# Thirteen small loads asked for two at a time behind later weight chunks, and a 64-byte buffer in front of the shared ones

## What was changed

The ten "small in" loads, the constants and the two loads of `vec` are no longer asked for ahead of chunk 4. A generator hands them out two at a time, ahead of each chunk from number 7 on (`RAW` is 4), so all thirteen are out by chunk 13; the head gains now come first, and the bias and the output gain later. Ahead of chunk 4 remain the norm gain and the two tiles of `x`. A buffer `line` of 16 floats per partition, which nothing uses, is allocated in front of the shared buffers.

```diff
         og = sb("og", [P, P])
 
+        line = sb("line", [P, 16])
         a1 = ExitStack()
...
+            def small_loads():
+
+                for head, name in enumerate(("moba_q_norm_g", "moba_k_norm_g", "fox_q_norm_g", "fox_k_norm_g",
+                                          "sa_q_gain_2", "sa_k_gain_2", "mem_q_gain_2", "mem_k_gain_2")):
+                    small(hgain[:, head, :], name, "small in")
+                    yield
+                sp.dma_start(cst[:, P:], dram["consts"][:, P:]).then_inc(sem("consts in"), 16)
+                yield
+                small(bf[:, :], "b_forget", "small in")
+                yield
+                small(og[:, :], "hg_out_gain_2", "small in")
+                yield
+                sp.dma_start(vec[0:3 * FT, :], dram["ffn_conv_w"][0].rearrange("a (b p) -> (a b) p", p=P))\
+                  .then_inc(sem("vec in"), 16)
+                yield
+                sp.dma_start(vec[3 * FT:4 * FT, :], dram["ffn_conv_b"][0].rearrange("(b p) -> b p", p=P))\
+                  .then_inc(sem("vec in"), 16)
+                yield
+
+            constants = small_loads()
             for n, c in enumerate(chunks):
...
                     for _ in tokens(x, "x", "x"):
                         pass
-                    small(bf[:, :], "b_forget", "small in")
-                    small(og[:, :], "hg_out_gain_2", "small in")
-                    for head, name in enumerate(("moba_q_norm_g", "moba_k_norm_g", "fox_q_norm_g", "fox_k_norm_g",
-                                              "sa_q_gain_2", "sa_k_gain_2", "mem_q_gain_2", "mem_k_gain_2")):
-                        small(hgain[:, head, :], name, "small in")
-                    sp.dma_start(cst[:, P:], dram["consts"][:, P:]).then_inc(sem("consts in"), 16)
-                    sp.dma_start(vec[0:3 * FT, :], dram["ffn_conv_w"][0].rearrange("a (b p) -> (a b) p", p=P))\
-                       .then_inc(sem("vec in"), 16)
-                    sp.dma_start(vec[3 * FT:4 * FT, :], dram["ffn_conv_b"][0].rearrange("(b p) -> b p", p=P))\
-                       .then_inc(sem("vec in"), 16)
+                if n > RAW + 2:
+                    next(constants, None)
+                    next(constants, None)
```

## The computation

```python
def reference(x, ..., mem_2, ...):
    x = first_block(x, ...)
    return second_block(x, mem_2, ...)

def first_block(x, attn_norm_g, w_in, ...):
    h = rms_norm(x, attn_norm_g[l])
    proj = jnp.einsum('bsd,de->bse', h, w_in[l])          # 1024 x 5128
    ...
    qa = partial_rope(rms_norm(split_heads(qa, N_MOBA_HEADS), moba_q_norm_g[l]), pos)
    ...
    g = causal_depthwise_conv(g, ffn_conv_w[l], ffn_conv_b[l])

def second_block(x, mem, w_in, w_out, w_mem_kv, ...):
    ...
    mem_n = rmsnorm(mem, norm_mem[layer])
    o_mem = mem_mix(mq, mem_n, w_mem_kv[layer], mem_q_gain[layer], mem_k_gain[layer])
    mixed = jnp.concatenate([o_hg, o_sa, o_mem], axis=-1)
    x = x + (mixed @ w_out[layer]).astype(x.dtype)
    h = rmsnorm(x, norm_ffn[layer])
    a, b = jnp.split(h @ w_ffn_in[layer], 2, axis=-1)
    return x + ((jax.nn.silu(a) * b) @ w_ffn_out[layer]).astype(x.dtype)
```

## Where the time went without the edit

| what | value |
|---|---|
| median time of 3 runs | 755.73 us (755.13 to 756.76) |
| time of the profiled execution | 754.33 us |
| its span | 752.5 us |
| granted TensorE clock, mean | 0.997 |
| PE busy | 734.5 us (98%) |
| DVE busy | 524.3 us (70%) |
| ACT busy | 473.1 us (63%) |
| DMA | 128.87 MB, mean 171 GB/s |

### Its profile

How to read it: one execution, slowest core, us unless ns; L and a number is a source line. 1 busy time by engine, 2 the same in 40 slices (tenths; PEclk the granted TensorE clock), 3 DMA queues, 4 the chain that set the end, 5 groups by cost and what they waited for, 6 DMA issues and landing times.

```text
span 752.5 us, 10829 instructions
## 1 busy us (share of the span) xinstructions
PE 734.5 (98%) x3887; PEld 609.1 (81%) x3887; DVE 524.3 (70%) x811; ACT 473.1 (63%) x746; POOL 12.0 (2%) x18
## 2 busy tenths in 40 slices
PE   8899999999999999999999999998799999999998
PEld 5778788887898888888888888766589888888886
DVE  5687586776776778677546478899976765567540
ACT  6676738867357788767526786656756766557420
POOL 0005000000000000000000000000000000000000
PEclk9999999999999999999999999999999999999999
DMA  8785465535357664547656456311157755566630
GB/s 281 267 268 176 135 185 163 155 124 158 120 183 237 224 222 149 185 137 230 210 168 177 147 153 189 107 57 57 34 164 233 243 189 170 170 224 218 208 105 28
DMA packets 70986, 128.87 MB, mean 171 GB/s; under 512 B 5575, under 2 KB 17823, under 8 KB 70944
## 3 DMA queue, kind: packets, MB, share of 16 engines
q1 hardware_dynamic: 70366, 125.91, 52.4%
q10 hardware_dynamic: 578, 2.40, 0.9%
HBM read 127.24 MB, written 1.05 MB: 170 GB/s over the span
## 4 chain that ended last, share of the span: by engine, by line
PE 87%; DMA 4%; DVE 4%; ACT 2%; issue 1%; SPq 1%; DVEq 0%; ACTq 0%
PE acc L601 26%; PE acc L603 26%; PE acc L602 26%; DMA b_raw<-in_w_in 3%; DMA b_x<-in_x 1%; PE banks L740 1%; PE banks L635 1%; PE banks L652 1%; DVE b_wlo L1487 1%; PE banks L917 1%; PE banks L667 1%; PE banks L622 1%; ACT b_whi L1032 1%; PE banks L781 1%; PE banks L681 1%
## 5 line engine op out<-in xcount | busy, mean ns | idle before, releaser
L1487 DVE TENSOR_TENSOR b_wlo<-b_raw,b_whi 128x1024 fp32r<-128x1024 f32 (+3 forms) x244 | 274.5, 1155 | 92.9 <-ACT b_whi L1032 91.8
L1032 ACT ACTIVATE b_whi<-b_raw 128x1024 fp32r<-128x1024 f32 (+3 forms) x244 | 239.4, 1003 | 121.1 <-PE acc L603 47.9
L601 PE MATMUL acc<-b_whi,b_hhi 128*128 128x512 f32 (+4 forms) x528 | 201.6, 382 | 3.2 <-DVE b_wlo L1487 1.6
L603 PE MATMUL acc<-b_wlo,b_hhi 128*128 128x512 f32 (+4 forms) x528 | 196.3, 372 | 0.0
L602 PE MATMUL acc<-b_whi,b_hlo 128*128 128x512 f32 (+4 forms) x528 | 196.1, 371 | 0.0
L601 PEld LDWEIGHTS acc<-b_whi,b_hhi 128*128 128x128 f32 x528 | 99.3, 188 | 23.3 <-DVE b_wlo L1487 3.2
L603 PEld LDWEIGHTS acc<-b_wlo,b_hhi 128*128 128x128 f32 x528 | 99.3, 188 | 15.5
L602 PEld LDWEIGHTS acc<-b_whi,b_hlo 128*128 128x128 f32 x528 | 99.5, 188 | 14.1
L601 PE MATMUL acc<-b_whi,b_ohi 128*128 128x512 f32 (+1 forms) x272 | 105.0, 386 | 0.3 <-DVE b_olo L2034 0.3
L603 PE MATMUL acc<-b_wlo,b_ohi 128*128 128x512 f32 (+1 forms) x272 | 102.8, 378 | 0.0
L602 PE MATMUL acc<-b_whi,b_olo 128*128 128x512 f32 (+1 forms) x272 | 102.6, 377 | 0.0
(11 more groups left out here) (259 smaller groups left out, 747.6 us busy)
## 6 DMA issues: line engine op xcount, KB each, us to landing
b_raw<-in_w_in SPq DMA_DIRECT2D x48, 512.0 KB, 4.3
b_raw<-in_w_ffn_up SPq DMA_DIRECT2D x40, 512.0 KB, 4.7
b_raw<-in_w_ffn_in SPq DMA_DIRECT2D x40, 512.0 KB, 4.6
b_raw<-in_w_ffn_down SPq DMA_DIRECT2D x22, 512.0 KB, 5.6
b_raw<-in_w_ffn_out SPq DMA_DIRECT2D x22, 512.0 KB, 4.2
b_raw<-in_w_out SPq DMA_DIRECT2D x16, 512.0 KB, 3.7
b_raw<-in_w_in SPq DMA_DIRECT2D x12, 412.0 KB, 3.6
b_raw<-in_w_in SPq DMA_DIRECT2D x8, 410.0 KB, 4.0
```

What stands on the lines that cost most here:

```text
L601: nc.tensor.matmul(o, a, wh, start=first, stop=False)
L603: mm = nc.tensor.matmul(o, a, wl, start=False, stop=last)
L1032: A(whi[:, n % SPLIT, 0:c["nk"], 0:c["n"]], raw[:, n % RAW, 0:c["nk"], 0:c["n"]], ACT.Copy)\
L1487: V.tensor_tensor(wlo[:, n % SPLIT, 0:c["nk"], 0:c["n"]], raw[:, n % RAW, 0:c["nk"], 0:c["n"]], whi[:, n % SPLIT, 0:c["nk"], 0:c["n"]].bit ...
```

## A guess before measuring

The prediction took the kernel to be bound by TensorE, busy 734.5 of 752.5 us. From 755.7 us it took off 1.9 us of waits in the head, the floats priced at nothing: 753.8 us, range 752.7 to 755.7.

## Measured

Run time stayed within half a per cent, down by 0.23%.

The changed kernel took 752.95 us (median of 8 runs, 751.7 to 755.23), the kernel before 754.9 us in 8 runs: ratio 0.9977, 95% interval 0.9967 to 0.9987, so 0.13 to 0.33% faster.

What follows compares the result with a forecast made beforehand.

Steps and rivals of the forecast that it cites:

- TensorE's idle time in the head would go: At the first product of w_in, TensorE's waits of 1.63 and 0.29 us both go, a gain of 1.9 us.
- the lead is kept to the end: From 28 us on TensorE has hardly a gap, so the lead won in the head should last to the end.
- the small loads delayed chunk 4 by the time of its request: In the sync engine's queue, thirteen small loads put off chunk 4's request to 15.37 us; after the change, about 10.2.
- The forecast that the chunk would be in place in time: Chunk 4, queued right behind x, lands by about 17 us, before ScalarE turns to it near 21.3.
- the small loads behind chunk 7 and later would harm nothing: Small loads of 32 to 336 KB go among chunks 7 to 13; the gain multiplication's last would land around 36 us.
- The other side: Small loads delay chunks 7 to 13 beyond their lead; TensorE idles 2 to 3 us, about 757 us; chance of slower 0.07.
- the sixteen unused floats are worth nothing: The sixteen floats shift later buffers by 64 bytes, priced at nothing, uncertainly.
- the first term: The gain of 1.9 us from TensorE's two waits in the head, 1.63 and 0.29 us, going away.

## Review

### Why the prediction was right in its total, and where its steps missed

The change has two causes of gain of about the same size, and the prediction had one of them. The moved loads take away a wait of TensorE for the first weight chunk of `w_in`: alone they gave a ratio of 0.9990. The unused buffer of sixteen floats moves two buffers of the feed-forward parts, whose matmuls then follow each other a little faster: alone it gave 0.9988. The prediction named 753.8 us and 1.9 us of gain; measured were 752.95 us and 1.95 us (by the ratio 0.9977, 1.7 us). That the two gains agree is luck, as two errors of opposite sign stand in the sum.

**That TensorE's idle time in the head would go: right, but only for part of the executions.** The step was that 1.63 us of waiting for chunk 4 (the first of `w_in`) and 0.29 us behind it vanish and that the lead is kept to the end. In the trace of the changed kernel both are gone, and the lead is still 2.0 us at 543 us. With the loads moved alone, though, the kernel took 754.0 beside 754.25 us (means 753.5 and 754.5; ratio 0.9990, 0.9979 to 1.0001), not 1.9 us less. The wait exists only when TensorE is early. The transpose of the convolution rows, a mark behind the head, stands at 56.3 to 57.0 us in five traces with the loads unmoved, whatever the start. With the loads moved it stands at 54.6 and 55.2 when TensorE's first transposes start at 7.7 and 8.5 us, and at 56.5 to 57.3 in the four traces where they start at 10.27. In the kernels with warm-up matmuls the start goes with the pace of the two small matmuls that spread a gain row, 2.0 to 2.3 us or 3.8; why it varies between executions of one program was not found. The term was read from one execution with an early start, and so was too large as a mean: about 0.8 us by the ratio of the loads alone, 1.2 us between the two kernels without warm-up matmuls (754.11 and 752.87 us), where both traces started early.

**That the small loads delayed chunk 4 by the time of its request: the wrong half of the mechanism.** The prediction blamed the request, made at 15.37 us though the buffer was free at 10.1, and gave the transfers of the small loads ahead of the chunk no time of their own. With the request held back to 17.78 us and no small load ahead of it, the chunk landed 4.0 us later, at 21.8; with the request at 15.37 behind thirteen small loads it took 8.2 us, until 23.6. The transfers ahead of it cost 4.2 us. The late request alone costs nothing that can be measured: the ratio of that kernel is 0.9981 (0.9967 to 0.9995), that of the full change 0.9977. The forecast that the chunk would be in place in time came out all the same, 17.7 us beside the 17 forecast.

**That the small loads behind chunk 7 and later would harm nothing: right.** The gains are multiplied at 42.59 us without a wait, and no gap of TensorE names them. The other side, that chunks 7 to 13 come late and cost 2 to 3 us, didn't come: in the two traces with an early start TensorE passed the mark behind the head about 2 us earlier than before.

**That the sixteen unused floats are worth nothing: wrong, they are worth 0.8 us.** The prediction gave no reason for the price of nothing, and called it uncertain. Alone the floats gave 753.46 beside 754.25 us (ratio 0.9988, 0.9979 to 0.9998), and put in front of the feed-forward buffers only, 753.13 beside 753.96 us (0.9987). They move the two buffers that 528 matmuls of the feed-forward parts load as stationary operand by 64 bytes, and these matmuls then follow each other every 227.1 ns instead of 229.0, 1.0 us in all. With 32 floats instead of 16 it is 233.3 ns, and the kernel took 756.08 beside 753.96 us. Why the places differ was not found; this is shown as a dependence on the place and no more.

The overestimate of the first term and the missing last one nearly cancel, by luck: 0.9990 for the loads times 0.9988 for the buffer is 0.9978, and 0.9977 was measured for both. The interval of the loads alone reaches 1.0001, so their share rests on this product, on the traces and on the pair without warm-up matmuls as well. The forecast time lies 0.85 us above the measured one because it started from three runs of the kernel before (755.7 us), whose median over eight is 754.9.

### What to carry to other kernels

A wait that one trace shows at a joint of two stages is worth its length only if the stage ahead ends as early in other executions: look at what sets that end, and take a second trace, before adding the wait to a sum. When a transfer lands late, compare its time from request to landing with that of an equal one behind an empty queue; here the difference, 4.2 us, was what stood ahead of it, and a request made 2.4 us later with nothing ahead landed earlier. An edit that moves addresses was no neutral edit in this kernel, which is bound by TensorE: compare the start-to-start times of the same matmuls before and after.

### What the runs showed of the hardware that was not expected

- Matmuls of one shape on one stationary buffer took 227.1, 229.0 or 233.3 ns from start to start, with the buffer at 167,040, 166,976 or 167,104 bytes, that is 0.8 and 2.7% more than the best place.
- In the first 9 us the same two matmuls (four rows) took 1.98 us in one execution of the kernel before and 3.78 in another, while the granted clock read 1.00 in both as they ran: there the pace of the matmuls tells the level, and the clock row doesn't. In the kernel without warm-up matmuls and with the loads moved, matmuls still took 0.63 us instead of 0.39 up to 14 us.
- Two warm-up matmuls on ones (3.78 us in the trace after) kept the gain matmuls waiting until 5.02 us; without them these start at 2.43. With the loads moved the kernel without them took 752.87 us (ratio 0.9978, 0.9967 to 0.9988) and with them 754.0 (0.9990, 0.9979 to 1.0001); as the intervals overlap, a gain by leaving them out is not shown.
